# Key and value compression: loads moved into the projection, even tokens copied to contiguous order by ScalarE

### What is the reference?

```python
def compress_tokens(kv, pe, w1, b1, w2, b2):
    B, T, G, HD = kv.shape
    nc = (T - CMP_BLOCK) // CMP_STRIDE + 1
    idx = np.arange(nc)[:, None] * CMP_STRIDE + np.arange(CMP_BLOCK)[None, :]
    blk = kv[:, idx] + pe[:, None, :]
    blk = jnp.swapaxes(blk, 2, 3).reshape(B, nc, G, CMP_BLOCK * HD)
    h = jax.nn.gelu(blk @ w1 + b1)
    return h @ w2 + b2
...
    gs = jax.nn.sigmoid(gate_logits.astype(jnp.float32)).astype(dt)
...
    return gc[..., 0:1] * o_cmp + gc[..., 1:2] * o_sel + gc[..., 2:3] * o_win
```

### What does the change do?

While the last round of the projection runs, SyncE loads the first key tile, the first weights and the position table into the space of projection weights that are no longer needed (`load_first`); those tensors lie at the right end of SBUF and live until the compression is over. Each raw tile is one transfer of 128 rows of 2047 tokens. In the compression, ScalarE copies the even columns of each raw tile into a contiguous array in the space of `b_sel`, which is otherwise unused so far, and the matmuls read 127 neighbouring columns of it. The wait between the loads of keys and of values is gone, the small constants are loaded after the values, and the sigmoid of the gates moves from the end of the compression to ScalarE's start in compressed attention. Nine more semaphores are cleared at the end of the projection.

```diff
@@ -39,9 +39,9 @@
 
 
 @contextmanager
-def phase_semaphores(nc):
-
-    taken = []
+def phase_semaphores(nc, adopted=()):
+
+    taken = list(adopted)
 
     def named(name):
         taken.append(nc.alloc_semaphore(name))
@@ -304,7 +304,15 @@
                         turn(2 * q + 3)
 
 
-def t_projection(nc, d, xnT, sums, w, w_in, spilled):
+def load_raw(sp, d, to, v, g):
+    from concourse import bass
+
+    rows = d["qkT"][T_KC + v][g * HD:(g + 1) * HD, :]
+    both = bass.AP(tensor=rows.tensor, offset=rows.offset, ap=[[1, 2], [T, HD], [1, T - 1]])
+    return sp.dma_start(to[:, 0:T - 1], both)
+
+
+def t_projection(nc, d, s, xnT, sums, w, w_in, spilled):
 
 
 
@@ -328,7 +336,7 @@
 
     FINAL = {(0, 0): 2, (1, 1): 5, (0, 1): 6, (1, 0): 7}
     with ExitStack() as ctx:
-        sem = ctx.enter_context(phase_semaphores(nc))
+        sem = ctx.enter_context(phase_semaphores(nc, [*w_in, *spilled]))
         sb = lambda name, shape: ctx.enter_context(nc.sbuf_tensor("p2_" + name, shape, fp32))
         w_more = sb("w_more", [P, 4, DT, P])
         outer = [sb(f"outer{k}", [P, 2, HK, P]) for k in range(3)]
@@ -425,6 +433,17 @@
                 sp.wait_ge(spilled[i], 32)
                 sp.dma_start(tokens[i][:, :, here], d["later"][i]).then_inc(x_in[i], 16)
 
+            def load_first():
+                sp.wait_ge(made[2], 7 * (ROUNDS - 1))
+                sp.wait_ge(made[3], 7 * (ROUNDS - 1))
+                for u in (1, UNITS + 1):
+                    for cols in range(2):
+                        slot, use = final_block(u, 0, cols)
+                        sp.wait_ge(stored[slot], 16 * (use + 1))
+                sp.dma_start(s.pe[:], d["cmp_pe"]).then_inc(s.pe_in, 16)
+                sp.dma_start(s.w1_first, d["cmp_w1"][0]).then_inc(s.w1_first_in, 16)
+                load_raw(sp, d, s.raw_first, 0, 0).then_inc(s.raw_first_in, 16)
+
             sp.dma_start(qscale[:], d["nsa_qscale"]).then_inc(qscale_in, 16)
             load_weights(1)
             for n in range(NN + 1):
@@ -435,6 +454,8 @@
                         sp.wait_ge(made[3], 7 * u)
                         load_weights(u + 1)
                     store(u - 1, 1, 0)
+                    if u == ROUNDS - 1:
+                        load_first()
                 if 7 * (UNITS - 1) < n <= 7 * UNITS:
                     load_tokens(n - 1 - 7 * (UNITS - 1))
                 if n < NN and i == 3:
@@ -682,12 +703,13 @@
     ACT = mybir.ActivationFunctionType
     AX = mybir.AxisListType
     NJ = CMP_BLOCK // 2
-    span = CMP_STRIDE * (NCMP - 1) + 1
     with ExitStack() as ctx:
-
-        raw = [[ctx.enter_context(nc.sbuf_tensor(f"c_raw{v}{g}", [P, T], fp32)) for g in range(GROUPS)] for v in range(2)]
-        w1 = [ctx.enter_context(nc.sbuf_tensor(f"c_w1{v}", [P, NJ, CMP_HIDDEN], fp32)) for v in range(2)]
-        pe_sb = ctx.enter_context(nc.sbuf_tensor("c_pe", [P, 2, NJ], fp32))
+        raw = [[s.raw_first if v == g == 0 else ctx.enter_context(nc.sbuf_tensor(f"c_raw{v}{g}", [P, T], fp32))[:] for g in range(GROUPS)]
+               for v in range(2)]
+        w1 = [s.w1_first, ctx.enter_context(nc.sbuf_tensor("c_w11", [P, NJ, CMP_HIDDEN], fp32))[:]]
+        pe_sb = s.pe
+
+        even = [[s.b_sel[:, v, g, 0:T // 2].rearrange("p (r b) -> p r b", r=CMP_STRIDE // 2) for g in range(GROUPS)] for v in range(2)]
         b1 = ctx.enter_context(nc.sbuf_tensor("c_b1", [P, 2], fp32))
         w2 = ctx.enter_context(nc.sbuf_tensor("c_w2", [P, 2, P], fp32))
         w2v = ctx.enter_context(nc.sbuf_tensor("c_w2v", [P, HD], fp32))
@@ -702,11 +724,11 @@
         pb = ctx.enter_context(nc.psum_tensor("c_pb", [P, 512], fp32))
         pk = ctx.enter_context(nc.psum_tensor("c_pk", [P, 512], fp32))
         pv = ctx.enter_context(nc.psum_tensor("c_pv", [P, 512], fp32))
-        vsw_in = sem("c_vsw_in")
         cleared = sem("c_cleared")
-        w1_in = [sem(f"c_w1_in{v}") for v in range(2)]
-        raw_in = [[sem(f"c_raw_in{v}{g}") for g in range(GROUPS)] for v in range(2)]
-        pe_in = sem("c_pe_in")
+        w1_in = [s.w1_first_in, sem("c_w1_in1")]
+        raw_in = [[s.raw_first_in if v == g == 0 else sem(f"c_raw_in{v}{g}") for g in range(GROUPS)] for v in range(2)]
+        pe_in = s.pe_in
+        even_ready = sem("c_even_ready")
         small_in = sem("c_small_in")
         spread_ready = sem("c_spread_ready")
         pe_w1_ready = sem("c_pe_w1_ready")
@@ -720,19 +742,13 @@
 
         @block.sync
         def _(sp):
-            for v in range(2):
-                if v == 1:
-                    sp.wait_ge(raw_in[0][1], 32)
-                sp.dma_start(w1[v][:], d["cmp_w1"][v]).then_inc(w1_in[v], 16)
-                for g in range(GROUPS):
-                    rows = slice(g * HD, (g + 1) * HD)
-                    sp.dma_start(raw[v][g][0:HD, :], d["qkT"][T_KC + v][rows, :]).then_inc(raw_in[v][g], 16)
-                    sp.dma_start(raw[v][g][HD:P, 0:T - 1], d["qkT"][T_KC + v][rows, 1:T]).then_inc(raw_in[v][g], 16)
-                if v == 0:
-                    sp.dma_start(pe_sb[:], d["cmp_pe"]).then_inc(pe_in, 16)
-                    for o, i in ((b1[:], d["cmp_b1"]), (w2[:], d["cmp_w2k"]), (w2v[:], d["cmp_w2v"]),
-                                 (b2k[:], d["cmp_b2k"]), (b2v[:], d["cmp_b2v"])):
-                        sp.dma_start(o, i).then_inc(small_in, 16)
+            load_raw(sp, d, raw[0][1], 0, 1).then_inc(raw_in[0][1], 16)
+            sp.dma_start(w1[1], d["cmp_w1"][1]).then_inc(w1_in[1], 16)
+            for g in range(GROUPS):
+                load_raw(sp, d, raw[1][g], 1, g).then_inc(raw_in[1][g], 16)
+            for o, i in ((b1[:], d["cmp_b1"]), (w2[:], d["cmp_w2k"]), (w2v[:], d["cmp_w2v"]),
+                         (b2k[:], d["cmp_b2k"]), (b2v[:], d["cmp_b2v"])):
+                sp.dma_start(o, i).then_inc(small_in, 16)
             sp.dma_start(s.cmp_slope[:], d["cmp_slope"]).then_inc(s.cmp_const_in, 16)
             sp.dma_start(s.cmp_valid[:], d["cmp_valid"]).then_inc(s.cmp_const_in, 16)
 
@@ -742,7 +758,7 @@
                 sp.dma_start(s.q[:, :, cols], d["qkT"][0:PAIRS, :, cols].rearrange("i p c -> p i c")).then_inc(s.q_in[c], 16)
 
             load_chunk(0)
-            sp.dma_start(s.vsw[:], d["vsw"]).then_inc(vsw_in, 16)
+            sp.dma_start(s.vsw[:], d["vsw"]).then_inc(s.vsw_in, 16)
             load_chunk(1)
             sp.dma_start(s.overlap[:], d["overlap"]).then_inc(s.select_in, 16)
             sp.dma_start(s.keep_force[:], d["sel_keep_force"]).then_inc(s.select_in, 16)
@@ -756,9 +772,10 @@
             def compress_group(v, g):
                 if g == 0:
                     pe.wait_ge(w1_in[v], 16)
-                pe.wait_ge(raw_in[v][g], 32)
+                pe.wait_ge(even_ready, 2 * v + g + 1)
                 for j in range(NJ):
-                    mm = nc.tensor.matmul(ph[2 * v + g][:, 0:NCMP], w1[v][:, j, :], raw[v][g][:, 2 * j:2 * j + span:CMP_STRIDE],
+                    b = j // (NJ // 2)
+                    mm = nc.tensor.matmul(ph[2 * v + g][:, 0:NCMP], w1[v][:, j, :], even[v][g][:, j % (NJ // 2), b:b + NCMP],
                                           start=(j == 0), stop=(j == NJ - 1))
                 mm.then_inc(ph_ready, 1)
 
@@ -793,7 +810,7 @@
                 dve.wait_ge(w1_in[v], 16)
                 if v == 1:
                     dve.wait_ge(pe_w1_ready, 1)
-                nc.vector.tensor_tensor(spread[:], w1[v][:], pe_sb[:, v, :].unsqueeze(2).to_broadcast([P, NJ, CMP_HIDDEN]),
+                nc.vector.tensor_tensor(spread[:], w1[v], pe_sb[:, v, :].unsqueeze(2).to_broadcast([P, NJ, CMP_HIDDEN]),
                                         ALU.mult).then_inc(spread_ready, 1)
                 dve.wait_ge(spread_ready, v + 1)
                 nc.vector.tensor_reduce(pe_w1[:, v, :], spread[:].rearrange("p j h -> p h j"), AX.X, ALU.add).then_inc(pe_w1_ready, 1)
@@ -810,6 +827,11 @@
 
         @block.scalar
         def _(act):
+            for v in range(2):
+                for g in range(GROUPS):
+                    act.wait_ge(raw_in[v][g], 16)
+                    nc.scalar.activation(even[v][g], raw[v][g].rearrange("p (b r) -> p r b", r=CMP_STRIDE)[:, 0:CMP_STRIDE:2, :],
+                                         ACT.Copy).then_inc(even_ready, 1)
             act.wait_ge(hid_zero, 1)
             for v in range(2):
                 act.wait_ge(bias_ready, v + 1)
@@ -817,8 +839,6 @@
                     act.wait_ge(ph_ready, 2 * v + g + 1)
                     nc.scalar.activation(hid[:, 2 * v + g, 0:NCMP], ph[2 * v + g][:, 0:NCMP], ACT.Gelu_apprx_tanh,
                                          bias=bias[:, v:v + 1]).then_inc(hid_ready, 1)
-            act.wait_ge(vsw_in, 16)
-            nc.scalar.activation(s.gates[:], s.vsw[:, :, V_GATE:V_DIFF], ACT.Sigmoid)
 
 
 def compressed_attention(nc, d, s, sem):
@@ -864,9 +884,9 @@
         pi = ctx.enter_context(nc.psum_tensor("a_pi", [P, GROUPS, 4, NBLK], fp32))
         stored = [sem(f"a_stored{b}") for b in range(2)]
```

(19 more changed lines are left out.)

### Where does the old version spend its time?

How to read it: one execution, slowest core, us unless ns; L and a number is a source line. 1 busy time by engine, 2 the same in 40 slices (tenths; PEclk the granted TensorE clock), 3 DMA queues, 4 the chain that set the end, 5 groups by cost and what they waited for, 6 DMA issues and landing times. The chain is left out here.

```text
span 3143.9 us, 41042 instructions
## 1 busy us (share of the span) xinstructions
PE 2811.6 (89%) x14110; PEld 1925.6 (61%) x14111; DVE 1701.9 (54%) x3408; ACT 1095.5 (35%) x2270; POOL 969.7 (31%) x968
## 2 busy tenths in 40 slices
PE   8989999899977699999989989999799999579980
PEld 4668888788866365666645556666444455456760
DVE  6665555655546766666666667787313222422227
ACT  0012222222215355555555456666211122123322
POOL 1246666566622501112131111100212233011116
PEclk9999999999987699999999989999899999789995
DMA  3332224322246101101020021100764243355848
GB/s 130 129 128 105 104 101 141 121 104 78 94 120 242 46 4 60 31 17 66 26 76 21 25 79 41 41 2 1 295 213 111 98 147 128 143 222 213 342 168 312
DMA packets 150216, 355.30 MB, mean 113 GB/s; under 512 B 13841, under 2 KB 61585, under 8 KB 143633
## 3 DMA queue, kind: packets, MB, share of 16 engines
q1 hardware_dynamic: 130016, 280.04, 25.3%
q0 software_dynamic: 13824, 50.34, 4.7%
q10 hardware_dynamic: 6192, 22.55, 1.8%
HBM read 230.52 MB, written 122.36 MB: 112 GB/s over the span
## 5 line engine op out<-in xcount | busy, mean ns | idle before, releaser
L539 ACT ACTIVATE p_kept<-p_a 128x256 f32<-128x256 f32 x336 | 128.9, 384 | 496.2 <-PE p_a L485 471.8
L1501 DVE CUSTOM_DVE_ANT_0 b_prob_s<-b_pq,b_sel 128x640 f32<-128x640 f32 (+5 forms) x192 | 168.6, 911 | 128.9 <-PE b_pq L1393 122.2
L1429 PE MATMUL b_po<-b_probT,vsw 128*64 128x256 f32 (+1 forms) x1824 | 231.7, 372 | 0.0
L1354 POOL TENSOR_TENSOR b_rate<-gates,b_total 128x256 f32<-128x256 f32 x64 | 37.9, 613 | 578.1 <-DVE b_total L1515 578.1
L1796 DVE CUSTOM_DVE_ANT_0 d_prob<-d_pq,d_bias 128x1024 f32<-128x1024 f32 (+6 forms) x192 | 167.9, 909 | 69.5 <-PE d_pq L1688 67.2
L1453 ACT ACTIVATE b_prob_s<-b_prob_s,b_neg 128x1152 f32<-128x1152 f32 (+15 forms) x128 | 152.8, 1195 | 127.6 <-DVE b_neg L1509 127.5
L1393 PE MATMUL b_pq<-ks,b_q 64*128 64x512 f32 (+3 forms) x688 | 164.7, 543 | 18.1 <-PEq L60 9.3
L1524 DVE COPY b_probT<-b_pt 128x512 f32<-128x512 f32 (+1 forms) x253 | 152.5, 629 | 46.1 <-PE b_pt L1416 45.6
L1688 PE MATMUL d_pq<-d_keys,d_q 64*128 64x512 f32 (+3 forms) x576 | 166.4, 563 | 4.6 <-DVE d_seg_max L1796 3.6
L1416 PE MATMUL b_pt<-ident,b_prob_s 128*128 128x128 f32 x1088 | 158.1, 282 | 7.5 <-DVE b_probT L1524 7.1
L1429 PEld LDWEIGHTS b_po<-b_probT,vsw 128*64 128x64 f32 x1824 | 107.3, 136 | 92.1 <-issue 54.3
(11 more groups left out here) (372 smaller groups left out, 6040.8 us busy)
## 6 DMA issues: line engine op xcount, KB each, us to landing
projT<-p_result SPq DMA_DIRECT2D x64, 512.0 KB, 2.8
y<-e_y ACTq DMA_DIRECT2D x43, 512.0 KB, 4.2
p_w<-in_wt SPq DMA_DIRECT2D x16, 1024.0 KB, 6.0
p_w_more<-in_wt SPq DMA_DIRECT2D x16, 1024.0 KB, 6.1
gates_T<-projT SPq DMA_DIRECT2D x64, 256.0 KB, 4.2
wgu<-in_w_gu SPq DMA_DIRECT2D x4, 4096.0 KB, 14.9
y<-b_q POOLq DMA_DIRECT2D x20, 512.0 KB, 21.5
p_xin<-in_x SPq DMA_DIRECT2D x16, 512.0 KB, 4.1
```

Source lines behind the costliest of these rows:

```text
L1429: mm = nc.tensor.matmul(po[u % 2][g * HD:(g + 1) * HD, o:o + w], s.vsw[:, kb, v0 + g * HD:v0 + (g + 1) * HD], probT[:, f % 4, g * w:(g + 1 ...
L1501: nc.vector.tensor_tensor_reduce(out=to, in0=pq[g][:, 0:nb * P], in1=away, scale=slopes[PAIRS * g + i], scalar=-3e38, op0=ALU.add, op1=ALU ...
```

### How long did it take before?

| what | value |
|---|---|
| median of three runs | 3150.69 us (3147.23 to 3152.24) |
| the profiled execution, its own time | 3145.67 us |
| its span in the profile | 3143.9 us |
| TensorE matmuls busy | 2811.6 us (89%) |
| ScalarE busy | 1095.5 us (35%) |
| last projection matmul group starts (L485) | 910.50 us |
| last projection result folded (L593) | starts at 912.22 us, takes 1.23 us |
| ScalarE copies 128x512 from PSUM to SBUF (L1468), mean | 555 ns |
| DMA engines busy from 929 to 985 us | 0.89 to 1.04 of their time |

### What was predicted before the run?

Loads were taken as the limit: last tile near 939.5, then copy, records, tail and clears, so attention starts near 950.5, 12 us earlier; less 3 us for queued traffic, a 9 us gain: 3141.5 us, range 3135 to 3149.

### What happened to the run time?

The edit cost 1.3% of the run time.

| kernel | median | runs (lowest to highest) |
|---|---|---|
| before | 3149.53 us | 4 (3147.23 to 3152.24) |
| changed | 3187.58 us | 4 (3183.64 to 3192.67) |

The change makes the kernel slower: ratio 1.0127, 95% interval 1.0113 to 1.0140, so about 40 us more (0.0127 x 3149.53; the medians differ by 38 us). The profiled execution took 3192.67 us, of which the span shows 3190.9.

What follows compares the result with a forecast made beforehand.

Steps and rivals of the forecast that it cites:

- the pace of the loads: In the compression stage, the remaining 4 MB move at 227 GB/s in 18.5 us, the last tile landing near 939.5.
- The strongest way to slower: 2047-token rows slow both tile halves, vsw lands later and ScalarE's wait holds attention up: 3158 us; chance of slower 0.06.
- The first wait: At the stage's start, the 9.9 us wait goes, since first tile and weights lie in SBUF already.
- The strided reading: In the stage's matmuls, 220 ns a record against 137 contiguous: up to 80 ns a record, little at the lower clock.
- ScalarE's copy: After the last raw tile lands, the copy adds about 1.1 us, twice the 555 ns of a 128x512 copy.
- The tail after the last matmul: From the stage's last matmul to attention's first scores, 4.4 us as before (958.05 to 962.46).
- The 3 us taken off for attention meeting more queued traffic: In attention, first stores meet more queued traffic, as later loads move forward by only 7 to 9 us: 3 us lost.
- Nine more semaphores to clear: The nine extra semaphore clears were put at about 0.5 us in the sum for attention's start.

### Why was the prediction wrong?

**The main cause, and the step that failed.** The changed kernel took 3187.58 us where 3141.5 was forecast, and it was slower than before, to which a chance of 0.06 had been given. The step that failed is the pace of the loads: the forecast moved the remaining 4 MB at the 227 GB/s of the kernel before, 18.5 us, with the last tile in near 939.5 us, and so treated the new transfer as the old ones in another wrapping. It was the transfer itself that changed. Its source is described as 2 shifts x 64 rows x 2047 tokens, with the 2 outermost, and it ran at a DMA share of 0.13, which is 2 of 16 engines, at 54 GB/s; the trace's packet records show two packets under way at a time. ScalarE could start on three such tiles, one after another, at 943.67, 965.89 and 987.11 us. With the same bytes in two transfers of 64 rows the last tile was in at 939.39 us and the kernel took 3141.09 us; with one transfer whose outermost dimension was the 64 rows, 3138.06 us. The single transfer put alone into the kernel before cost 60.7 us (3206.63 against 3145.95). The Trainium skill states this under "DMA: Bandwidth & Descriptors", section "Rules for kernel authors": an outermost dimension of size c below 16 confines the whole transfer to at most c engines. The traces agree: 0.13 with the 2 outermost, 0.98 to 1.02 with 64. No run here tried a size between 2 and 64. The form of the transfer stood in the diff, the `[1, 2]` in front of `[T, HD]`; no row of the kernel before could show it.

**The loss by stages.** From the stage's first load to the first scores of attention: 43.3 us before, 79.3 us changed, 33.9 us with two transfers, 29.1 us with the rows outermost. The changed stage is 36 us longer; another 2.1 us lie ahead of it, 0.6 of them in the hand-over from the projection (last below) and 1.5 in the projection's last fold, which starts between 912.20 and 913.69 us in the six traces (before, changed and four variants) and shows no dependence on what was changed. The kernels with two transfers and with the rows outermost were run beside a kernel before of 3145.95 us, the changed one beside 3149.53 us.

**The strongest way to slower** was put as slow 2047-token rows and a late vsw holding up the exponentials, 3158 us, for which no sum was given. It was the wrong mechanism as well: with full aligned rows and the 2 outermost, the kernel took 3185.69 us all the same. It was also about five times too small (8 us above before, where 38 to 40 were measured), since it moved one wait by a few microseconds and not three waits by 20. In all these kernels vsw was in when attention asked for it.

**What held, and what was luck.** The first wait did fall away, 9.9 us before against 2.1 us. With two transfers the last tile was in at 939.39 us against 939.5 forecast, and the stage was limited by its loads as the forecast had it. That this kernel's 3141.09 us is so close to the 3141.5 forecast is luck: attention started at 954.05 us, not near 950.5, and against the kernel before that was run beside it (3145.95 us) the gain was 4.9 us, with an interval of 1.6 to 9.4, where 9 was forecast. With the rows outermost it was 7.9 us.

**The terms of the sum.** The strided reading was priced at up to 80 ns a record. At the upper clock level (1.00 is 2.4 GHz) a contiguous record took 115 ns (7.38 / 64) with the rows outermost, against 223 ns strided in the kernel before (29 records in 6.46 us, from 935.72), so reading every 16th column costs about 108 ns. At the lower level (0.50) it costs nothing: there 15 records took 3.56 us strided (from 929.08) and 3.54 us contiguous (from 921.87), both near 237 ns. So the copy pays only while the clock is high, as the forecast supposed. "SBUF — State Buffer" of the Trainium skill, section "Door 1: The DMA port swizzle (why `[64,N]` ≈ `[32,N]`)", says that a stride beyond 4 fp32 values crosses to a new line at each access and pays for it; 223 against 115 ns agrees. ScalarE's copy takes 1.92 to 1.96 us, not 1.1: twice the time of a 128x512 copy from PSUM was too little. It too reads with a stride, which may be the reason; no run separates it.

**The tail and the 3 us.** The tail after the last matmul was put at 4.4 us and took 8.35 us with two transfers (945.70 to 954.05) and 9.76 us with the rows outermost (939.11 to 948.87). The 3 us taken off for attention meeting more queued traffic do not show: from its first scores to the first transposes of the next stage (`b_pt`) it is 147.0 us before, 144.9 us with two transfers and 146.8 us with the rows outermost.

**Where part of the gain went back.** With the rows outermost, the last result of the compression was written at 942.79 us, but attention started only at 948.87. In between, every engine that computes was idle and SyncE was still issuing the stage's later loads, the last of them at 947.79 to 948.42 us, 0.45 us before the start; the DMA engines were full (389 GB/s from 938 to 947 us). So the stage ends when SyncE has issued its list into a full queue. That holds in all six traces: attention's first scores start 0.44 or 0.45 us after SyncE's last issue of the stage ends, in the kernel before too (962.01 and 962.46 us, its last computation done at 960.85) and in the changed one (1000.10 and 1000.55, its last result written at 997.43), where the narrow tiles had held up SyncE's list. The tail of 4.4 us read from the kernel before therefore already held 1.2 us of waiting for SyncE, and the faster the compression, the more of its gain goes into this wait: 3.7 us with two transfers, 5.6 us with the rows outermost. This is read from the order of events; no kernel was run that moves these loads.

**The hand-over.** From the start of the projection's last fold to the stage's first instruction it is 7.56 us changed (913.69 to 921.25), 7.57 and 7.55 us with two transfers and with the rows outermost, and 6.93 us before (912.22 to 919.15). Nine more semaphores to clear were forecast at 0.5 us, which fits the 0.6; no run changes them alone.

### What carries over to other kernels?

When a diff changes how a transfer is described, read the outermost dimension before its bytes: here the merged transfer with a leading dimension of 2 was far slower than the two that it replaced. In a profile this is a wait for a DMA with a low DMA share, here 0.13, while loads are outstanding; the stages here that were bound by fast loads showed a share near 1. And when loads are moved into an earlier stage, look at what ends the shortened one: it may be the issue of its other loads. Last, compare a variant's time with the kernel before that was run beside it, and not with a forecast made from another set of runs.

### What did the runs show of the hardware that was not expected?

- Merging two 64-row transfers into one to all 128 partitions was itself worth something, in the right order of dimensions. With the rows outermost the last tile of 1 MB was in 2.57 us after the one before it (929.64 and 932.21 us), in two transfers to 64 partitions each 4.71 us (934.68 and 939.39). The DMA share was 0.98 to 1.02 in both, so all 16 engines were busy, but a packet of one 8188-byte row took 309 ns in the median with the rows outermost and 616 ns in the halves; 16 packets at a time make 424 and 213 GB/s of that (estimates). In the narrow transfer such a packet also took 309 ns: its engines were no slower, only fewer. The stage took 29.1 us against 33.9 us with two transfers; the kernels' times, 3138.06 and 3141.09 us, are too close to tell apart. (The window of 227 GB/s in the kernel before and that of 262 GB/s with two transfers also contain weights, which go to 128 partitions in one transfer.) "SBUF — State Buffer" of the Trainium skill, section "Door 1: The DMA port swizzle (why `[64,N]` ≈ `[32,N]`)", says that partitions 0 to 63 reach 8 of 16 ports, with about 218 GB/s as the limit. The 213 GB/s agree. The ports were not tried by themselves here: the single transfer also reads each row twice in succession.
- While transfers on 2 engines were under way, SyncE's issues stood still. With one such tile, the weights and a second tile already issued, the issue of the third tile took until 941.65 us (18.7 us), and the next one, of a constant of 1 KB, took 19.2 us (941.69 to 960.90), where with two transfers for each tile the same issues took 0.6 us. So a narrow transfer held up what SyncE issued behind it, and not only its own data.
